# First-layer input, gate and convolution matrices as unsplit float32, and state space chunk 0 ahead of the convolution

## The chip, the cores and the metric

One NeuronCore of one Trainium2 chip runs the whole program. The metric is the device time of one execution in microseconds (us). Three runs of the kernel before took 3779.41, 3782.0 and 3783.74 us, median 3782.0.

## The reference

Three layers over 256 tokens of width 2048, in float32. The first layer, which the change touches, up to its mixture:

```
h = rmsnorm(x, norm_mix)
proj = h @ w_in                      # 2048 -> 2*1024 (conv) + 1024 (ssm) + 2*2048 (gates)
glu = a[:, :1024] * sigmoid(a[:, 1024:]);  y = causal depthwise conv(glu, 31 taps) + b
branch_conv = silu(layernorm(y)) @ conv_w_out
u = ssm_in;  states = scan(lam_bar, b_bar @ u);  y = Re(c @ states) + d * u
z = gelu(y);  branch_ssm = (z @ w_val) * sigmoid(z @ w_gate)
gates = sigmoid(gate_in + b_gate)
x = x + (gates0 * branch_conv + gates1 * branch_ssm) @ w_out
```

Behind it come a retrieval of expert rows (peer) in the same layer, a gated delta layer, an attention layer and a last norm.

## The kernel before

Activations lie with channels on the 128 partitions and the 256 tokens along the free axis. All big matrices are cut into 272 blocks of 128 x 2048 float32 (1 MB each), in the order in which they are used (`PLAN`). Blocks 0 to 7 are the state space input u; 8 to 23 the GLU value and gate columns (two value blocks, two gate blocks, four times); 24 to 39 the second branch's gates; 40 to 63 the first branch's gates and `conv_out` (four gate blocks, two `conv_out` blocks, four times); 64 to 79 (`B_VG` = 64) `w_val` and `w_gate`; then `w_out`, `w_q`, and, behind the peer stage, the later layers.

SyncE loads block n into one of five slots `w_raw` once block n-5 is done. Each block is multiplied in three passes of a reduced float32 type (`float32r`): ScalarE copies each quarter block into a high half (`w_hi`, `hi_quarter`), VectorE or GpSimd subtracts it from the raw quarter to get the low half (`w_lo`, `lo_quarter`; `pool_quarters(n)` says how many of the four are GpSimd's), and TensorE sums high x high, high x low and low x high (`passes`): 16 x 3 matmuls of 128 x 256 a block. The activations are split in the same way: h into `h_hi` and `h_lo` (`normalise`, `high_of_h`, `low_of_h`), the convolution's result into `conv_hi` and `conv_lo`. All small matmuls (sums over partitions, the state space's own) are plain float32.

The order of the work is a list made in Python and walked by every engine, each taking its own entries in order. `mix_order` makes that of blocks 8 to 63. `block_order` yields, for each quarter of a block, the split of the same quarter of block n+2 and the quarter's matmuls, and after every second quarter one step of a side list (`step`), two steps a block. The side list is `convolution()` and then `ssm()`:

- `convolution()`: for each of 8 channel groups c, 31 taps on VectorE (`taps`, in 4 parts; each tap a scalar-tensor-tensor instruction that adds to `conv`), held until GLU result c//2 is there. Then mean (TensorE sums, ScalarE, VectorE), square, and norm in two halves. In the sums TensorE waits for the last tap.
- `ssm()`: for each of 8 chunks c: `load_bc` (a DMA on ScalarE's queue), `phase_start` and `phase` on GpSimd (a table of cosines and sines, doubled in 8 steps from 1 to 256 columns), `ssm_bu` (TensorE, 8 calls into four PSUM banks), then on VectorE `ssm_c`, `ssm_turn`, `ssm_in`, `ssm_scan`, `ssm_back`, `ssm_state`; then `ssm_y` (TensorE waits for the state, VectorE adds the skip, ScalarE a Gelu). A chunk has nine steps. GpSimd makes the table of chunk 0 ahead of the list, and its `phase_start` for chunk 1 waits for the sums of squares of the convolution, because `phase1` shares memory with `glu`; from chunk 2 on it waits for the `back` step two chunks earlier.

PSUM banks 0 to 2 take the big products in turn, bank 3 the sums, 4 to 7 the state space. A GLU value bank comes free when VectorE has made the GLU product. All of a chunk's and the convolution's VectorE instructions stand in one queue with its low halves.

In the profile most instructions carry the line of a helper: L924 are the matmuls of blocks (`passes`), L929 all other float32 matmuls, L982 transposes, L1482 VectorE tensor-tensor, L1490 VectorE scalar-tensor-tensor, L1670 the scan, L2039 every ScalarE instruction, L2427 GpSimd tensor-tensor.

Of the kernel before, what the change touches and what calls it, by code (L numbers as in the profile page):

```python
# [8 lines left out]
F32R = mybir.dt.float32r  # L9
# [135 lines left out]

def lo_counts():

    on_dve, on_pool, d, g = [], [], 0, 0
    for n in range(B_END):
        g += pool_quarters(n)  # L150
        d += 4 - pool_quarters(n)
        on_dve.append(d)
        on_pool.append(g)
    return on_dve, on_pool
# [95 lines left out]
def mix_order():  # L250
# [24 lines left out]

    def ssm():
        yield ("load_bc", 0)
        yield None
        filling = iter(())
        for c in range(8):  # L280
            yield from filling
# [33 lines left out]

    def branches():
        yield from convolution()
        yield from ssm()

# [309 lines left out]
def build(nc, x, consts, params, weights, bcT, keysT, u_tab, v_tab, a_small, rel_rev, out):  # L629
# [29 lines left out]
    def Pm(name, k=0, n=1):  # L659
# [16 lines left out]
    glu = place("glu", 104, 8, T + TAPS - 1)  # L676
    conv_hi, conv_lo, conv = place("conv_hi", 185, 8, T, dtype=F32R), \
        place("conv_lo", 113, 8, T, dtype=F32R), place("conv", 113, 8, T)
# [93 lines left out]
    conv_pe = Steps([sem("conv_pe")], ["mean", "square"])  # L772
    conv_hi_ready, conv_lo_ready = sem("conv_hi_ready"), sem("conv_lo_ready")
    ssm_pe = Steps([sem("ssm_pe")], ["bu", "y"])
# [118 lines left out]
    def tensor():  # L893
# [14 lines left out]
        def take(n):  # L908
            pe.wait_ge(hi_ready, 4 * (n + 1))
            if LO_DVE[n]:  # L910
                pe.wait_ge(lo_dve, LO_DVE[n])
            if LO_POOL[n]:
                pe.wait_ge(lo_pool, LO_POOL[n])

        def halves_of(n):
            width = PLAN[n][3]
            return [v.rearrange("p (k n) -> p k n", n=width) for v in (w_hi[n % NHI], w_lo[n % NSLOT])]

        def passes(w, xs, out_, wk, xk, start, stop, weights_move=False):
            pairs = ((w[0], xs[0]), (w[0], xs[1]), (w[1], xs[0])) if not weights_move else \  # L920
                ((w[0], xs[0]), (w[1], xs[0]), (w[0], xs[1]))
            for i, (a, b) in enumerate(pairs):
                lhs, rhs = (wk(a), xk(b)) if not weights_move else (xk(b), wk(a))
                last = nc.tensor.matmul(out_, lhs, rhs, start=start and i == 0, stop=stop and i == 2,  # L924
                                        skip_group_check=True)
            return last
# [4 lines left out]
        def wait_h(use):  # L931

            def wait(k):
                g = k // 4
                pe.wait_ge(h_hi_ready, 4 * use + g + 1)
                if g % 2:
                    pe.wait_ge(h_lo_pool, 2 * use + g // 2 + 1)
                else:
                    pe.wait_ge(h_lo_dve, 2 * use + g // 2 + 1)
            return wait  # L940
# [60 lines left out]
        def wait_conv(k):  # L1001
            pe.wait_ge(conv_hi_ready, k // 4 + 1)
            pe.wait_ge(conv_lo_ready, k // 4 + 1)

        value_bank = [0]
        for what, *at in MIX:
            if what == "take":
                take(*at)
            elif what == "mm":
                n = at[0]  # L1010
                if PLAN[n][0] == "conv_out":
                    quarter(*at, n, wait_conv, (conv_hi, conv_lo), 8)
                else:
                    quarter(*at, n - n % 2, wait_h(0), (h_hi, h_lo), NCH)
            elif what == "value":
# [462 lines left out]
    def vector():  # L1478
# [13 lines left out]
        def lo_quarter(n, q):  # L1492

            if q < pool_quarters(n):
                return
            cols = slice(q * BLOCK // 4, (q + 1) * BLOCK // 4)
            dve.wait_ge(hi_ready, 4 * n + q + 1)
            tt(w_lo[n % NSLOT][:, cols], w_raw[n % NSLOT][:, cols], w_hi[n % NHI][:, cols],
               ALU.subtract).then_inc(lo_dve, 1)

        def normalise(use, src, gains, root):

            dve.wait_ge(root_ready, use + 1)
            nc.vector.reciprocal(root, root).then_inc(inverse_ready, 1)
            dve.wait_ge(inverse_ready, use + 1)
            for g in range(4):
                for c in range(4 * g, 4 * g + 4):
                    t = stt(h_raw[:, c, :], src[:, c, :], Pm(gains, c), root, ALU.mult, ALU.mult)
                t.then_inc(h_norm, 1)
                if g % 2 == 0:  # L1510
                    cs = slice(4 * g, 4 * g + 4)
                    dve.wait_ge(h_hi_ready, 4 * use + g + 1)
                    tt(h_lo[:, cs], h_raw[:, cs], h_hi[:, cs], ALU.subtract).then_inc(h_lo_dve, 1)
# [5 lines left out]
        for c2 in range(8):  # L1519
            dve.wait_ge(turned, c2 + 1)  # L1520
            nc.vector.tensor_copy(xT[:, 2 * c2:2 * c2 + 2, :],
                                  ps[:, c2 % 3, :].rearrange("p (h t) -> p h t", h=2)).then_inc(xT_ready, 1)
        for n in range(2):
            for q in range(4):
                lo_quarter(n, q)
        dve.wait_ge(params_loaded, 16)
# [64 lines left out]
        for what, *at in MIX:  # L1591
# [13 lines left out]
            elif what == "taps":  # L1605
                c, part = at
                for k in range(8 * part, min(8 * part + 8, TAPS)):
                    w = Pm("dw_w", k * 8 + c)
# [11 lines left out]
            elif what == "conv_norm":  # L1620
# [5 lines left out]
                for c in range(4 * half, 4 * half + 4):  # L1626
                    stt(conv[:, c, :], conv[:, c, :], Pm("ln_g", c), mean, ALU.mult, ALU.mult).then_inc(cd, 1)
                cs = slice(4 * half, 4 * half + 4)
                dve.wait_ge(conv_hi_ready, half + 1)
                tt(conv_lo[:, cs], conv[:, cs], conv_hi[:, cs], ALU.subtract).then_inc(conv_lo_ready, 1)  # L1630
            elif what == "ssm_c":
# [403 lines left out]
    def scalar():  # L2035
# [5 lines left out]
        def hi_quarter(n, q):  # L2041

            cols = slice(q * BLOCK // 4, (q + 1) * BLOCK // 4)
            act.wait_ge(slot_loaded[n % NSLOT], 16 * (n // NSLOT + 1))
            if n >= NHI:
                act.wait_ge(block_done, ended(n - NHI))
            fn(w_hi[n % NHI][:, cols], w_raw[n % NSLOT][:, cols], ACT.Copy).then_inc(hi_ready, 1)

# [28 lines left out]
        act.wait_ge(params_loaded, 16)  # L2077
        for n in range(2):
            for q in range(4):
                hi_quarter(n, q)  # L2080
        root_of(0, x_sq)
        high_of_h(0)

# [19 lines left out]
        for what, *at in MIX:  # L2103
# [21 lines left out]
            elif what == "conv_norm":  # L2125
# [7 lines left out]
                cs = slice(4 * half, 4 * half + 4)  # L2133
                act.wait_ge(*conv_act.of(0, ("silu", 4 * half + 3)))
                fn(conv_hi[:, cs], conv[:, cs], ACT.Copy).then_inc(conv_hi_ready, 1)
            elif what == "load_bc":
# [286 lines left out]
    def gpsimd():  # L2423
# [5 lines left out]
        def lo_quarter(n, q):  # L2429
            if q >= pool_quarters(n):  # L2430
                return
            cols = slice(q * BLOCK // 4, (q + 1) * BLOCK // 4)
            pool.wait_ge(hi_ready, 4 * n + q + 1)
            tt(w_lo[n % NSLOT][:, cols], w_raw[n % NSLOT][:, cols], w_hi[n % NHI][:, cols],
               ALU.subtract).then_inc(lo_pool, 1)

        def low_of_h(use):
            for g in (1, 3):
                cs = slice(4 * g, 4 * g + 4)
                pool.wait_ge(h_hi_ready, 4 * use + g + 1)  # L2440
                tt(h_lo[:, cs], h_raw[:, cs], h_hi[:, cs], ALU.subtract).then_inc(h_lo_pool, 1)

        for n in range(2):
            for q in range(4):
                lo_quarter(n, q)
        low_of_h(0)
        for what, *at in U:
            if what == "split":
                lo_quarter(*at)

# [251 lines left out]
```

## Time and profile before

| | us |
|---|---|
| median of 3 runs | 3782.0 |
| profiled execution | 3782.42 |
| its span, first to last instruction | 3781.1 |
| TensorE busy | 3095.7 (82%) |
| VectorE busy | 2269.5 (60%) |
| GpSimd busy | 1589.4 (42%) |
| ScalarE busy | 1144.9 (30%) |

The span is that of one execution. Times of rows count from its first instruction. PE is TensorE, PEld its weight load, DVE VectorE, ACT ScalarE, POOL GpSimd; PEclk is the granted TensorE clock as a share of 2.4 GHz. The ends of matmuls are modelled, their starts are not, so a price per matmul is read from start to start.

### The profile page before, as it was taken

How to read it: one execution, taken by the hardware profiler on the slowest of the kernel's cores; microseconds unless marked ns; L12 is line 12 of the kernel's file. 1: busy time of each engine (PE TensorE's matmuls, PEld its weight loads, DVE VectorE, ACT ScalarE, POOL GpSimd, SP SyncE). 2: the span in 40 equal slices, each digit the busy share in tenths (PEclk: the TensorE clock that was granted, in tenths of full speed). 3: DMA queues.
4: the chain of work that ended last, by engine and by line, in shares of the span. 5: the costliest groups of instructions: out<-in, count | busy, mean ns of one | idle time of the engine just before them, and what ended most of it. 6: DMA issues, size and time to landing. Idle time of an engine off the chain costs nothing.

```text
span 3781.1 us, 43340 instructions
## 1 busy us (share of the span) xinstructions
PE 3095.7 (82%) x17636; PEld 2426.7 (64%) x17636; DVE 2269.5 (60%) x3213; ACT 1144.9 (30%) x2181; POOL 1589.4 (42%) x1352
## 2 busy tenths in 40 slices
PE   6756767798777777778778888799888889899999
PEld 6756666698733333333333333798888878899997
DVE  4897777655566766555544443576555544565663
ACT  3323323344311111112000001444333333454553
POOL 1745999322355555555555553123222222221221
PEclk9878888899988898988888889799888889999999
DMA  4322333454599999999999998233222212444444
GB/s 167 125 89 95 109 106 105 146 177 145 201 368 402 400 399 396 404 412 376 422 421 422 422 421 351 76 129 107 95 88 86 86 66 102 166 161 163 159 154 145
DMA packets 118854, 837.99 MB, mean 222 GB/s; under 512 B 12928, under 2 KB 14976, under 8 KB 17920
## 3 DMA queue, kind: packets, MB, share of 16 engines
q0 software_dynamic: 73728, 536.90, 34.7%
q1 hardware_dynamic: 40320, 287.33, 21.4%
q10 hardware_dynamic: 4608, 10.99, 0.9%
q8 instruction: 140, 2.29, 0.2%
q14 instruction: 58, 0.48, 0.0%
HBM read 833.08 MB, written 2.10 MB: 221 GB/s over the span
## 4 chain that ended last, share of the span: by engine, by line
PE 55%; DMA 16%; DVE 13%; POOL 12%; ACT 3%; issue 2%; ACTq 0%; POOLq 0%; DVEq 0%
PE ps L924 33%; PE ps L929 22%; DMA v_buf<-v_tab,expert 15%; DVE conv L1490 5%; POOL phase L2427 4%; POOL u_buf L2519 3%; POOL w_lo L2427 3%; POOL phase_tmp L2427 2%; DVE u_buf L1788 2%; DVE qkv L1490 1%; DVE h_raw L1490 1%; DVE w_lo L1482 1%; DVE top_i L1728 1%; DVE top L1726 0%; DMA x_tok<-x 0%
## 5 line engine op out<-in xcount | busy, mean ns | idle before, releaser
L929 PE MATMUL ps<-v_buf,diag 128*128 128x512 f32 x2048 | 1019.1, 661 | 296.8 <-DMA v_buf<-v_tab,expert 270.7
L2427 POOL TENSOR_TENSOR w_lo<-w_raw,w_hi 128x512 fp32r<-128x512 f32 x356 | 503.6, 1426 | 1324.9 <-ACT w_hi L2039 1324.9
L929 PEld LDWEIGHTS ps<-v_buf,diag 128*128 128x128 f32 x2048 | 430.4, 213 | 874.1 <-issue 563.2
L924 PE MATMUL ps<-h_hi,w_hi 128*128 128x256 f32 x2944 | 874.6, 297 | 138.9 <-DVE glu L1482 66.0
L1482 DVE TENSOR_TENSOR w_lo<-w_raw,w_hi 128x512 fp32r<-128x512 f32 x732 | 638.4, 916 | 370.5 <-ACT w_hi L2039 370.2
L924 PE MATMUL ps<-h_lo,w_hi 128*128 128x256 f32 x2944 | 850.6, 289 | 0.0
L924 PE MATMUL ps<-h_hi,w_lo 128*128 128x256 f32 x2944 | 849.6, 289 | 0.0
L1788 DVE CUSTOM_DVE_ANT_0 u_buf<-u_buf,h_tok 128x2048 f32<-128x2048 f32 x256 | 578.6, 2289 | 292.1 <-DMA u_buf<-u_tab,expert 291.9
L2039 ACT ACTIVATE w_hi<-w_raw 128x512 fp32r<-128x512 f32 x1088 | 601.0, 620 | 389.3 <-PE ps L924 362.2
L924 PEld LDWEIGHTS ps<-h_hi,w_hi 128*128 128x128 f32 x2944 | 583.7, 198 | 157.0 <-issue 145.3
L924 PEld LDWEIGHTS ps<-h_lo,w_hi 128*128 128x128 f32 x2944 | 584.1, 198 | 5.8 <-issue 5.5
L924 PEld LDWEIGHTS ps<-h_hi,w_lo 128*128 128x128 f32 x2944 | 582.7, 198 | 0.0
L2519 POOL DMA_INDIRECT u_buf<-u_tab,expert x256 | 401.3, 1568 | 230.7 <-DVE dots L1788 162.8
L2531 POOL DMA_INDIRECT v_buf<-v_tab,expert x256 | 323.5, 1264 | 379.6 <-PE ps L929 352.7
L2039 ACT ACTIVATE coef<-dots 128x4 f32<-128x4 f32 x64 | 13.1, 205 | 865.5 <-DVE dots L1788 865.5
L929 PE MATMUL ps<-core,core 128*128 128x64 f32 (+1 forms) x1152 | 186.3, 321 | 57.9 <-ACT core L2039 37.6
L929 PEld LDWEIGHTS ps<-core,core 128*128 128x128 f32 x1152 | 173.0, 233 | 67.1 <-ACT core L2039 42.0
L1490 DVE SCALAR_TENSOR_TENSOR conv<-glu,par,conv 128x256 f32<-128x256 f32 x240 | 175.7, 732 | 8.6
L2039 ACT ACT_TABLE_LOAD x119 | 152.7, 1283 | 5.0 <-issue 2.9
L2427 POOL TENSOR_TENSOR core<-core,cst 128x512 f32<-128x512 f32 x64 | 92.5, 1449 | 107.1 <-PE ps L929 69.3
L1726 DVE MAX8 top<-scores 128x8 f32<-128x128 f32 x64 | 18.5, 290 | 181.3 <-ACT scores L2039 180.2
L1482 DVE TENSOR_TENSOR core<-core,ps 128x256 f32<-128x256 f32 (+1 forms) x104 | 44.2, 457 | 127.4 <-PE ps L929 126.0
(262 smaller groups left out, 4062.3 us busy)
## 6 DMA issues: line engine op xcount, KB each, us to landing
w_raw<-weights SPq DMA_DIRECT2D x272, 1024.0 KB, 4.8
u_buf<-u_tab,expert POOLq DMA_INDIRECT x256, 11.5
v_buf<-v_tab,expert POOLq DMA_INDIRECT x256, 12.1
x_tok<-x ACTq DMA_DIRECT2D x2, 1024.0 KB, 18.2
bc<-bcT ACTq DMA_DIRECT2D x8, 256.0 KB, 2.6
x_tok<-x ACTq DMA_DIRECT2D x1, 2048.0 KB, 7.9
hankel<-rel_rev ACTq DMA_DIRECT2D x1, 2048.0 KB, 9.7
out<-y SPq DMA_DIRECT2D x8, 256.0 KB, 4.5
```

The lines of the kernel that those rows point to most:

```text
L924: last = nc.tensor.matmul(out_, lhs, rhs, start=start and i == 0, stop=stop and i == 2, skip_group_check=True)
L929: return nc.tensor.matmul(out_, lhsT, rhs, start=start, stop=stop, skip_group_check=True)
L1482: return nc.vector.tensor_tensor(out_, a, b, op)
L1490: return nc.vector.scalar_tensor_tensor(out=out_, in0=a, scalar=s, in1=b, op0=op0, op1=op1)
L1726: nc.vector.max(out=o, in_=values).then_inc(rd, 1)
L1728: nc.vector.max_index(out=ix, in_max=o, in_values=values).then_inc(rd, 1)
L1788: nc.vector.tensor_tensor_reduce(out=u_buf[i], in0=u_buf[i], in1=h_tok[:, t, :], scale=1.0, scalar=0.0, op0=ALU.mult, op1=ALU.add, accum_o ...
L2039: return nc.scalar.activation(out_, a, func, **kw)
L2427: return nc.gpsimd.tensor_tensor(out_, a, b, op)
L2519: nc.gpsimd.indirect_dma_start(out=u_buf[i], out_offset=None, in_=u_tab, in_offset=bass.IndirectOffsetOnAxis(ap=expert[t][:, k:k + 1], axi ...
L2531: nc.gpsimd.indirect_dma_start(out=v_buf[i], out_offset=None, in_=v_tab, in_offset=bass.IndirectOffsetOnAxis(ap=expert[t][:, k:k + 1], axi ...
```

## The change

Blocks 0 to 63 (`whole(n)`) are no longer split: TensorE multiplies the raw float32 slot by `h_raw` (or by `conv`) in one float32 matmul per 128 x 128 piece, waiting only for the slot's load, `h_norm` and the convolution's silu. Their high and low halves, those of the first layer's h and of the convolution's result are left out on ScalarE, VectorE and GpSimd. The split buffers are counted by `NTH_SPLIT` from block 64 on. In the side list, chunk 0 of the state space comes ahead of the convolution, the others behind it, and the taps stand in 5 parts of at most 7. `phase1` moves to memory that `h_hi` no longer needs, and the wait of `phase_start` for the sums of squares goes; `sig` and `mean` move to the place of `conv_hi`. Blocks from 64 on are computed as before.

```diff
+def whole(n):
+    return n < B_VG
+SPLIT = [n for n in range(B_END) if not whole(n)]
+NTH_SPLIT = {n: i for i, n in enumerate(SPLIT)}
 def pool_quarters(n):
-    if 10 <= n < 14:
+    if whole(n):
         return 0
-    if 14 <= n < 32:
-        return 4
-    if 32 <= n < 66:
+    if n < 66:
         return 2
     return 1
...
 def block_order(n, limit, every, count, side):
-        if n + 2 < limit:
+        if n + 2 < limit and not whole(n + 2):
             yield ("split", n + 2, q)
...
-            for part in range(4):
+            for part in range(5):
                 yield ("taps", c, part)
-                if part < 3:
+                if part < 4:
                     yield None
...
     def branches():
+        yield from ssm(range(1))
         yield from convolution()
-        yield from ssm()
+        yield from ssm(range(1, 8))
...
-    sig, mean = place("sig", 161, 2, T), place("mean", 163, T)
+    sig, mean = place("sig", 185, 2, T), place("mean", 187, T)
-    phase = [place("phase0", 153, 2, 4, T), place("phase1", 104, 2, 4, T)]
+    phase = [place("phase0", 153, 2, 4, T), place("phase1", 64, 2, 4, T)]
...
         def take(n):
-            pe.wait_ge(hi_ready, 4 * (n + 1))
+            if whole(n):
+                pe.wait_ge(slot_loaded[n % NSLOT], 16 * (n // NSLOT + 1))
+                return
+            pe.wait_ge(hi_ready, 4 * (NTH_SPLIT[n] + 1))
...
         def halves_of(n):
+            if whole(n):
+                return [w_raw[n % NSLOT].rearrange("p (k n) -> p k n", n=width)]
...
         def passes(w, xs, out_, wk, xk, start, stop, weights_move=False):
+            if len(w) == 1:
+                pairs = ((w[0], xs[0]),)
...
-                quarter(*at, B_U, wait_h(0), (h_hi, h_lo), NCH)
+                quarter(*at, B_U, wait_h(0), (h_raw,), NCH)
...
-                    quarter(*at, n, wait_conv, (conv_hi, conv_lo), 8)
+                    quarter(*at, n, wait_conv, (conv,), 8)
...
         act.wait_ge(params_loaded, 16)
-        for n in range(2):
-            for q in range(4):
-                hi_quarter(n, q)
         root_of(0, x_sq)
-        high_of_h(0)
...
             elif what == "phase_start":
                 c, = at
-                pool.wait_ge(*conv_pe.of(0, "square"))
                 pool.wait_ge(phase_ready, c)
```

## Rows read from the trace of the kernel before

**Rows 1.** Busy time by stretch: us, PE, PEld, DVE, ACT, POOL, PEclk, DMA share, GB/s.
```profile
121.30:312.70 191.40, 98.63 (x732) 97.73 (x731) 182.61 (x251) 35.27 (x66) 96.40 (x70) 0.75 0.24 88
...
341.30:700.50 359.20, 244.02 (x1888) 226.59 (x1888) 265.30 (x262) 110.75 (x192) 328.58 (x422) 0.82 0.30 105
700.50:1000.00 299.50, 288.07 (x2327) 286.17 (x2328) 162.06 (x228) 132.16 (x238) 64.51 (x47) 0.97 0.46 161
```
**Rows 2.** The chain of waits over the first 1000 us, shares by line.
```profile
by line: PE ps L924 33.8%; DVE conv L1490 18.0%; POOL phase L2427 15.0%; POOL w_lo L2427 10.2%; POOL phase_tmp L2427 6.1%; PE ps L929 3.7%; issue 1.7%; DMA x_tok<-x 1.5%; DVE work L1482 1.4%; DVE h_raw L1490 1.3%; DVE w_lo L1482 0.7%; DVE h
```
**Rows 3.** Waits, 341.3 to 700.5 us: total us, times, longest.
```profile
DVE work L1482 <- POOL phase L2427: 65.1, 7, 12.4
```
**Rows 4.** Timeline of the start: start, us, engine, line, instruction, count, idle before.
```profile
30.73 1.13 PE L929 MATMUL ps<-x_sq,cst 128*128 128x256 f32 x4 [0.56 <-ACT x_sq L2039]
...
36.35 0.47 ACT L2039 ACTIVATE x_sq<-ps,par 128x256 f32<-128x256 f32 x1
...
39.08 1.67 DVE L1490 SCALAR_TENSOR_TENSOR h_raw<-xT,par,x_sq 128x256 f32<-128x256 f32 x4
...
43.24 0.55 PE L924 MATMUL ps<-h_hi,w_hi 128*128 128x256 f32 x1 [11.38 <-DVE h_lo L1482]
```
**Rows 5.** Float32 sums and a block: chain, timeline, weight loads by group (busy, mean ns).
```profile
312.74 5.19 PE ps L929 x16
317.93 5.75 PE ps L924 x48
...
323.52 3.62 PE L929 MATMUL ps<-conv_sq,cst 128*128 128x256 f32 x16
...
L929 PEld LDWEIGHTS ps<-conv_sq,cst 128*128 128x128 f32 x16 | 3.0, 190 | 0.4
```
**Rows 6.** Timeline at the end of the u blocks and the first phase instruction.
```profile
96.83 0.60 ACT L2039 ACTIVATE uT<-ps 128x512 f32<-128x512 f32 x1 [3.50 <-PE ps L924]
...
101.63 0.22 POOL L2461 COPY phase<-disc 128x4 f32<-128x4 f32 x1 [8.49 <-DVE disc L1487]
```
**Rows 7.** Taps by group from 300 and 130 us; GpSimd's timeline beside the second.
```profile
L1490 DVE SCALAR_TENSOR_TENSOR conv<-glu,par,conv 128x256 f32<-128x256 f32 x24 | 11.6, 485 | 0.9
...
L1490 DVE SCALAR_TENSOR_TENSOR conv<-glu,par,conv 128x256 f32<-128x256 f32 x25 | 34.8, 1391 | 0.9
...
130.14 35.53 POOL L2427 TENSOR_TENSOR w_lo<-w_raw,w_hi 128x512 fp32r<-128x512 f32 x25
```
**Rows 8.** VectorE's timeline: chunk 0, and the turns of chunks 1 and 7.
```profile
349.56 4.48 DVE L1482 TENSOR_TENSOR work<-ps,phase 128x2048 f32<-128x2048 f32 x2
...
356.38 1.29 DVE L1482 TENSOR_TENSOR w_lo<-w_raw,w_hi 128x512 fp32r<-128x512 f32 x2
...
362.29 3.43 DVE L1482 TENSOR_TENSOR w_lo<-w_raw,w_hi 128x512 fp32r<-128x512 f32 x2
...
370.32 2.40 DVE L1482 TENSOR_TENSOR work<-work 128x1024 f32<-128x1024 f32 x2
...
394.87 4.49 DVE L1482 TENSOR_TENSOR work<-ps,phase 128x2048 f32<-128x2048 f32 x2 [10.61 <-POOL phase L2427]
...
672.78 4.49 DVE L1482 TENSOR_TENSOR work<-ps,phase 128x2048 f32<-128x2048 f32 x2 [12.38 <-POOL phase L2427]
```
**Rows 9.** GpSimd's timeline: a small phase step, the 64 column step, low halves.
```profile
397.55 0.38 POOL L2427 TENSOR_TENSOR phase<-phase 128x4 f32<-128x4 f32 x2
...
651.85 0.55 POOL L2427 TENSOR_TENSOR phase<-phase 128x64 f32<-128x64 f32 x2
...
653.55 2.56 POOL L2427 TENSOR_TENSOR w_lo<-w_raw,w_hi 128x512 fp32r<-128x512 f32 x2
```
**Rows 10.** TensorE's timeline: a chunk's output matmuls and the next chunk's input matmuls.
```profile
421.56 1.94 PE L929 MATMUL ps<-work,cnew 128*32 128x256 f32 x16 [9.73 <-DVE work L1482]
...
427.17 1.15 PE L929 MATMUL ps<-uT,bc 32*128 32x256 f32 x16
```
**Rows 11.** TensorE's timeline: the first matmul of block 64.
```profile
700.54 0.55 PE L924 MATMUL ps<-z_hi,w_hi 128*128 128x256 f32 x1 [3.48 <-DVE z_lo L1482]
```

More of the change, by code:

```diff
@@ L149, in lo_counts @@
     for n in range(B_END):
-        g += pool_quarters(n)
-        d += 4 - pool_quarters(n)
+        if not whole(n):
+            g += pool_quarters(n)
+            d += 4 - pool_quarters(n)
         on_dve.append(d)
@@ L274, in fill, with ssm @@
             yield ("phase", c, n)
[L276 to L280, printed above, removed]
+    filling = iter(())
+    def ssm(chunks):
+        nonlocal filling
+        if 0 in chunks:
+            yield ("load_bc", 0)
+            yield None
+        for c in chunks:
             yield from filling
@@ L916, in halves_of @@
             width = PLAN[n][3]
-            return [v.rearrange("p (k n) -> p k n", n=width) for v in (w_hi[n % NHI], w_lo[n % NSLOT])]
+            if whole(n):
+                return [w_raw[n % NSLOT].rearrange("p (k n) -> p k n", n=width)]
+            return [v.rearrange("p (k n) -> p k n", n=width) for v in (w_hi[NTH_SPLIT[n] % NHI], w_lo[n % NSLOT])]
         def passes(w, xs, out_, wk, xk, start, stop, weights_move=False):
-            pairs = ((w[0], xs[0]), (w[0], xs[1]), (w[1], xs[0])) if not weights_move else \
-                ((w[0], xs[0]), (w[1], xs[0]), (w[0], xs[1]))
+            if len(w) == 1:
+                pairs = ((w[0], xs[0]),)
+            elif weights_move:
+                pairs = ((w[0], xs[0]), (w[1], xs[0]), (w[0], xs[1]))
+            else:
+                pairs = ((w[0], xs[0]), (w[0], xs[1]), (w[1], xs[0]))
             for i, (a, b) in enumerate(pairs):
                 lhs, rhs = (wk(a), xk(b)) if not weights_move else (xk(b), wk(a))
-                last = nc.tensor.matmul(out_, lhs, rhs, start=start and i == 0, stop=stop and i == 2,
+                last = nc.tensor.matmul(out_, lhs, rhs, start=start and i == 0, stop=stop and i == len(pairs) - 1,
                                         skip_group_check=True)
@@ L1011, in tensor @@
                 if PLAN[n][0] == "conv_out":
-                    quarter(*at, n, wait_conv, (conv_hi, conv_lo), 8)
+                    quarter(*at, n, wait_conv, (conv,), 8)
                 else:
-                    quarter(*at, n - n % 2, wait_h(0), (h_hi, h_lo), NCH)
+                    quarter(*at, n - n % 2, wait_h(0), (h_raw,), NCH)
             elif what == "value":
@@ L1496, in lo_quarter @@
             cols = slice(q * BLOCK // 4, (q + 1) * BLOCK // 4)
-            dve.wait_ge(hi_ready, 4 * n + q + 1)
-            tt(w_lo[n % NSLOT][:, cols], w_raw[n % NSLOT][:, cols], w_hi[n % NHI][:, cols],
+            dve.wait_ge(hi_ready, 4 * NTH_SPLIT[n] + q + 1)
+            tt(w_lo[n % NSLOT][:, cols], w_raw[n % NSLOT][:, cols], w_hi[NTH_SPLIT[n] % NHI][:, cols],
                ALU.subtract).then_inc(lo_dve, 1)
@@ L1509, in normalise @@
                 t.then_inc(h_norm, 1)
-                if g % 2 == 0:
+                if use and g % 2 == 0:
                     cs = slice(4 * g, 4 * g + 4)
-                    dve.wait_ge(h_hi_ready, 4 * use + g + 1)
+                    dve.wait_ge(h_hi_ready, 4 * (use - 1) + g + 1)
                     tt(h_lo[:, cs], h_raw[:, cs], h_hi[:, cs], ALU.subtract).then_inc(h_lo_dve, 1)
@@ L1606, in vector @@
                 c, part = at
-                for k in range(8 * part, min(8 * part + 8, TAPS)):
+                for k in range(7 * part, min(7 * part + 7, TAPS)):
                     w = Pm("dw_w", k * 8 + c)
@@ L2044, in hi_quarter @@
             act.wait_ge(slot_loaded[n % NSLOT], 16 * (n // NSLOT + 1))
-            if n >= NHI:
-                act.wait_ge(block_done, ended(n - NHI))
-            fn(w_hi[n % NHI][:, cols], w_raw[n % NSLOT][:, cols], ACT.Copy).then_inc(hi_ready, 1)
+            i = NTH_SPLIT[n]
+            if i >= NHI:
+                act.wait_ge(block_done, ended(SPLIT[i - NHI]))
+            fn(w_hi[i % NHI][:, cols], w_raw[n % NSLOT][:, cols], ACT.Copy).then_inc(hi_ready, 1)
         def acc_of(held):
@@ L2432, in lo_quarter @@
             cols = slice(q * BLOCK // 4, (q + 1) * BLOCK // 4)
-            pool.wait_ge(hi_ready, 4 * n + q + 1)
-            tt(w_lo[n % NSLOT][:, cols], w_raw[n % NSLOT][:, cols], w_hi[n % NHI][:, cols],
+            pool.wait_ge(hi_ready, 4 * NTH_SPLIT[n] + q + 1)
+            tt(w_lo[n % NSLOT][:, cols], w_raw[n % NSLOT][:, cols], w_hi[NTH_SPLIT[n] % NHI][:, cols],
                ALU.subtract).then_inc(lo_pool, 1)
@@ L2439, in low_of_h @@
                 cs = slice(4 * g, 4 * g + 4)
-                pool.wait_ge(h_hi_ready, 4 * use + g + 1)
+                pool.wait_ge(h_hi_ready, 4 * (use - 1) + g + 1)
                 tt(h_lo[:, cs], h_raw[:, cs], h_hi[:, cs], ALU.subtract).then_inc(h_lo_pool, 1)
[L2443 to L2449, printed above, removed]
         (dt_, r_, th, n_, s_, c_, k_re, k_im, m2, tmp) = (disc[:, i, :] for i in range(10))
```

25 lines of the change are left out of this document (8 added, 17 removed).

## The prediction

> **What bounds the kernel now.** I read the stages first, by busy time and clock per stretch, then the chain of waits, then the waits of the slow stretch. The change touches only what ends where the value and gate matrices (blocks 64 on) begin, at 700.54 us [rows 11], so the question is when that instruction starts afterwards. Until then no engine is bound throughout. From 121 to 313 us VectorE is busy 182.6 of 191.4 us, TensorE half of it at a mean clock of 0.75; from 341 to 700 us GpSimd is busy 328.6 of 359.2 us, TensorE 244 [rows 1]. The chain shows the same order: 18.0% of the first 1000 us goes to the convolution's taps on VectorE, some 31% to GpSimd's phase tables and low halves, 33.8% to TensorE [rows 2]. In the second stretch VectorE waits 65.1 us for GpSimd's phases [rows 3]. So the engines that make the splits are the bound, and TensorE, which the change loads more, has room there.
>
> **The change part by part.** *Removed:* for 64 blocks 256 high halves on ScalarE and 256 low halves (by the block rule 146 on GpSimd, 110 on VectorE), the halves of h and of the convolution's result, and 64 x 48 = 3072 matmuls in the reduced type. *Added:* 64 x 16 float32 matmuls of 128x256, each two instructions, as the convolution's sums show (8 calls, 16 records). *Moved:* chunk 0's 10 steps (two bc loads on ScalarE's queue, 32 matmul records, 21 VectorE instructions, a Gelu) ahead of the taps; on GpSimd the phases of chunk 1 no longer wait for the convolution.
>
> *A block on TensorE.* Today it takes 5.75 us at full clock. The float32 stream of the squares, fresh weights loaded for every instruction, has 16 instructions in 3.62 us of which the last is 0.38 us long: 0.216 us from start to start, so 32 x 0.216 = 6.9 us a block [rows 5]. Bounds: 5.75 us below; above, a weight load that nothing hides, 190 ns each [rows 5], 6.9 + 32 x 0.19 = 13 us. I take 6.9, the same shape and type in the same array.
>
> The Trainium skill ("TensorE: Matmul & The Clock Gate", Weight-path perf modes) speaks against the change here: the fast weight load is not had by FP32 weights, and its LDWEIGHTS section gives columns / 1.2 ns, an estimated 107 ns for 128. Exposed, that would be 3.4 us a block and would eat the gain; the pitch of 0.216 us agrees with loads that stay hidden.
>
> *Start.* The sums of squares end at 31.86 us, but the root comes at 36.35 us, behind eight high halves of blocks 0 and 1; TensorE starts at 43.24 us, after the first h group's halves too [rows 4]. Without them: root at 31.9, the h instructions 2.73 us later at 34.6 and four of them in 1.67 us as now [rows 4]: first matmul at 36.3 us. A table load that isn't ahead of the root would add up to 1.3. Eight blocks of 6.9 us, and 2 us for a cold clock (the mean matmuls, starting cold, took 5.19 us where 3.45 is the warm price, rows 5): the u blocks end at 93.5, now 96.8 [rows 6]. The early start is nearly all paid back by the dearer block.
>
> *Chunk 0.* GpSimd's first phase instruction comes 4.8 us after ScalarE's last u copy [rows 6], so at 98.4. Phase tables take 28.5 us now (101.63 to 130.14, rows 6, 7) beside VectorE's low halves. Alone: steps of 64 to 512 columns run from 651.85 to VectorE's turn at 672.78 [rows 8] less two pairs of low halves at 2.56 us, 15.8; the four smaller ones some 1.2 each, three pairs of 0.38 and gaps [rows 9]: 21 us, ready at 119.5. VectorE then does turn, in, scan, back and state: 349.56 to 372.72 less the low halves' 1.29 and 3.43 = 18.5 us [rows 8], 0.7 for the first GLU product and 5 (0 to 14, one short GpSimd instruction ahead of each of 14) for phase table 1 beside it: 143.7. The output matmuls take 1.94 [rows 10] and the skip add 0.5: taps start at 146.3, now 121.3. Nothing covers this delay of 25 us. TensorE, 5 blocks on at about 130, waits too.
>
> *Taps.* 24 taps ran in 11.6 + 0.9 us where GpSimd was idle, 0.52 each; 25 took 34.8 us while GpSimd ran 25 low halves without a gap [rows 7]. 248 x 0.52 and three GLU products: 130.4 us. GpSimd has only the tail of phase table 1 and table 2 beside them, 20 to 34 us of work. In the row, VectorE lost 22 of 35.5 us; phase instructions are mostly shorter. I take 16, bounds 0 and 34. Taps end at 292.7, now 312.7. TensorE has run ahead to the middle of block 29 by then: the last GLU product lies 79 taps (41 us) ahead of the end and frees the bank for block 26, and 3.5 blocks from there are 24 us, so it is waiting (about 14 us). Today it stands at the middle of block 27.
>
> The Trainium skill ("SBUF — State Buffer", on the shared port pair) has VectorE instructions with two SBUF inputs and GpSimd ones excluding each other, the loser fully blocked. By that the taps would pay up to the whole 34 us, 18 more than I take; the direction is borne out by the row, a tap of 1.39 us against 0.485 us alone.
>
> *From there TensorE is the bound.* Steps are handed out two a block: mean in block 29, chunk 1's input matmuls in the middle of block 31, nine steps a chunk, chunk 7's output in the middle of block 62. So: mean matmuls 5.19 (cold), 34.5 blocks x 6.9 = 238.0, square matmuls 3.45, seven times 1.15 + 1.94 [rows 10] = 21.6, and 2.1 for the last gated product and z's low half ahead of block 64: 270.4. A chunk is 4.5 x 6.9 + 3.1 = 34.1 us of TensorE. VectorE needs 18.5 us and some contention between input and output matmuls, where TensorE has 4 blocks = 27.6: hidden, with 4 to 9 us to spare; with that cover gone it costs the excess, seven times. GpSimd: a chunk takes (672.78 - 394.87) / 6 = 46.3 us now [rows 8], with ten low halves of 1.28 to 1.42 us among them; without those at most 33, below 34.1, and tables 1 and 2 are made already. What is late next is thus TensorE itself.
>
> **Sum.** 292.7 + 270.4 = 563.1 against 700.5: 137.4 us less. Behind it nothing differs. The profiled execution took 3782.4 us (span 3781.1), the median of the runs is 3782.0, so 3782.4 - 137.4 = 3645.
>
> **Rivals.**
> *GpSimd keeps the pace of the chunks.* For: 91% busy there, and each VectorE instruction with two inputs in its way. The square matmuls end at 308.3, and some 30 us on (an estimate: ten for the norm, four for C, sixteen of the 18.5 for turn to back) chunk 1's back step lets table 3 start, at 338.6; five tables (3 to 7) at the full 46.3 us, chunk 7's 25.4, 1.5 blocks 10.4 and 2.1 give 608: 3690. It decides from 37.3 us a table. Against: the ten low halves go.
> *The taps stay slow.* At the present 191 us for the stage they end at 337.7, 45 us later: 3690. Against: GpSimd has 96.4 us of work in that stretch now [rows 1] and 20 to 34 afterwards.
> *On the other side: the weight load of float32 is not hidden* where each load brings new data. A block is 13 us: 8 x 6.1 = 49 later at the u blocks, 16.5 x 13 = 214 instead of 146 in the taps' stage, 34.5 x 6.1 = 210 behind: 3645 + 327 = 3972. For: each record of a load lasts 190 ns. The rule cited above points this way. Against: the 0.216 us pitch with as many loads [rows 5]. It makes the kernel slower once a block costs over 10.1 us (137 us over 42.5 blocks), 0.316 us an instruction.
> *The u blocks and chunk 0 cost more, the rest less:* a smaller matter of 10 to 20 us either way, inside the range.
>
> **How the numbers follow.** Forecast 0.72; GpSimd's pace or slow taps 0.18 together (halfway outcomes are likelier than the ends); better than forecast by over 20 us 0.06; unhidden loads or another loss 0.04, of which 0.03 end slower. What a measurement of this kernel can tell from no change is about 0.2%, 7.6 us. Below, taps without any contention give 3629, and a few us of start 3622; above I go to the two rivals' 3690. Faster 0.96, same 0.01, slower 0.03.
>
> **What would show it.** Records of h_raw by w_raw at 0.216 us pitch and granted clock 1.0 from the mean matmuls on; the first at about 36 us; taps between 146 and 293 us at a mean near 0.59 us; TensorE almost without a gap from 293 to 563 with chunks 34 us apart; GpSimd idle between table 2 and table 3. It is wrong if TensorE waits at the chunks' output matmuls for VectorE, if a block takes over 7.5 us warm, or if blocks from 64 on take longer than now.

## The result, and the profile after

The changed kernel takes 3626.7 us, the median of four runs (3625.70 to 3632.84); the kernel before took 3780.7 beside it (four runs, 3778.43 to 3783.74). The ratio is 0.9596, 95% interval 0.9579 to 0.9612: 4.0% faster. The forecast of 3645 was 18 us too slow; the time lies near the low end of the range (3622 to 3690). The profiled execution took 3626.4 us, its span is 3625.1.

Busy time by stretch first, columns as in [rows 1], with cuts where the changed kernel's stages now end: u blocks, chunk 0, taps, the stretch from the mean matmuls to block 64, and what follows (PEclk, the granted clock, is the third number from the end).

```profile
38.07:94.98 56.91, 56.91 (x257) 49.82 (x257) 4.61 (x12) 1.79 (x3) 0.00 (x0) 0.97 0.35 130
94.98:143.66 48.68, 38.43 (x194) 32.03 (x193) 26.53 (x51) 7.13 (x10) 41.35 (x92) 0.89 0.39 141
143.66:284.07 140.41, 117.80 (x528) 102.13 (x526) 131.93 (x252) 5.17 (x9) 33.60 (x59) 0.94 0.34 120
284.22:550.34 266.12, 264.11 (x1361) 223.56 (x1361) 179.97 (x185) 49.30 (x76) 120.38 (x255) 0.99 0.42 150
550.34:1000.00 449.66, 388.35 (x2655) 338.08 (x2656) 256.56 (x429) 154.09 (x286) 137.79 (x100) 0.92 0.59 226
```

The fourth row answers to the second of [rows 1]: TensorE is busy in 264.1 of 266.1 us at a clock of 0.99, where it had 244 of 359, and GpSimd falls from 328.6 to 120.4 us. In the third row VectorE is still the bound, busy in 131.9 of 140.4 us.

The chain of waits over the first 1000 us (shares by line) answers to [rows 2]: the blocks' passes (now L943) rise from 33.8 to 56.5%, the taps (L1511) fall from 18.0 to 12.8%, and GpSimd's phases from 15.0 to 1.4%.

```profile
by line: PE ps L943 56.5%; DVE conv L1511 12.8%; PE ps L948 10.5%; DVE u_buf L1804 2.4%; DMA v_buf<-v_tab,expert 2.1%; issue 1.9%; POOL u_buf L2520 1.8%; DMA x_tok<-x 1.5%; POOL phase L2437 1.4%; DVE work L1503 1.2%; DVE h_raw L1511 0.8%; P
```

The same chain from 284 us, its pieces in order of time (start, us, what). Mean matmuls, a block, square matmuls, a block, then chunk after chunk: output matmuls 1.00, half a block 3.65, input matmuls 1.08, four blocks 27.82. That is 33.55 us a chunk, and nothing stands between the pieces.

```profile
283.59 0.50 DVE conv L1511
284.08 0.14 issue
284.22 5.08 PE ps L948 x16
289.30 6.91 PE ps L943 x32
296.20 3.45 PE ps L948 x16
299.66 6.91 PE ps L943 x32
306.56 1.07 PE ps L948 x16
307.64 27.82 PE ps L943 x128
335.46 1.00 PE ps L948 x16
336.46 3.65 PE ps L943 x16
340.12 1.08 PE ps L948 x16
341.19 27.82 PE ps L943 x128
```

The waits before block 64 (us in all, times, longest). VectorE waited seven times for a phase table, 65.1 us [rows 3]; it does so once, for table 0. TensorE waits 16.2 us for the last tap and 10.2 for chunk 0's state.

```profile
DVE work L1503 <- POOL phase L2437: 16.3, 1, 16.3
...
PE ps L948 <- DVE conv L1511: 16.2, 1, 16.2
...
PE ps L948 <- DVE work L1503: 10.2, 1, 10.2
```

Block 64 on TensorE's timeline starts at 550.34 us, 150.2 ahead of [rows 11]:

```profile
550.34 0.35 PE L943 MATMUL ps<-z_hi,w_hi 128*128 128x256 f32 x1 [2.01 <-DVE z_lo L1503]
```

### The profile page after: what moved, and what is told of

It is laid out like the page before. It is cut to its first block, busy times and chain, and to the rows that moved or that the text cites. A ratio compares the mean times of both kernels' runs of the same rounds, so it can differ in the third digit from the quotient of the medians.

```text
span 3625.1 us, 40667 instructions
## 1 busy us (share of the span) xinstructions
PE 3136.3 (87%) x16612; PEld 2415.4 (67%) x16612; DVE 2100.7 (58%) x3099; ACT 1001.2 (28%) x1919; POOL 1307.0 (36%) x1204
## 4 chain that ended last, share of the span: by engine, by line
PE 64%; DMA 16%; DVE 12%; POOL 4%; ACT 2%; issue 2%; ACTq 0%; DVEq 0%; POOLq 0%
PE ps L943 40%; PE ps L948 23%; DMA v_buf<-v_tab,expert 15%; DVE conv L1511 4%; POOL u_buf L2520 3%; DVE u_buf L1804 2%; DVE qkv L1511 1%; DVE top_i L1744 1%; DVE h_raw L1511 1%; DVE w_lo L1503 0%; DVE top L1742 0%; DMA x_tok<-x 0%; ACT core L2055 0%; POOL phase L2437 0%; DVE work L1503 0%
## 5 line engine op out<-in xcount | busy, mean ns | idle before, releaser
L2437 POOL TENSOR_TENSOR w_lo<-w_raw,w_hi 128x512 fp32r<-128x512 f32 x210 | 279.8, 1333 | 1183.0 <-ACT w_hi L2055 1183.0
L943 PE MATMUL ps<-h_hi,w_hi 128*128 128x256 f32 x2048 | 602.9, 294 | 27.9 <-DVE h_lo L1503 13.1
L943 PE MATMUL ps<-h_hi,w_lo 128*128 128x256 f32 x2048 | 583.5, 285 | 0.0
L943 PE MATMUL ps<-h_lo,w_hi 128*128 128x256 f32 x2048 | 583.4, 285 | 0.0
L2055 ACT ACTIVATE w_hi<-w_raw 128x512 fp32r<-128x512 f32 x832 | 460.7, 619 | 187.2 <-PE ps L943 160.1
L943 PEld LDWEIGHTS ps<-h_hi,w_hi 128*128 128x128 f32 x2048 | 396.9, 194 | 35.8 <-issue 30.3
L943 PE MATMUL ps<-h_raw,w_raw 128*128 128x256 f32 x1792 | 396.8, 383 | 12.1 <-DVE glu L1503 6.5
L943 PEld LDWEIGHTS ps<-h_lo,w_hi 128*128 128x128 f32 x2048 | 397.1, 194 | 5.7 <-issue 5.5
L943 PEld LDWEIGHTS ps<-h_hi,w_lo 128*128 128x128 f32 x2048 | 396.5, 194 | 0.0
L943 PEld LDWEIGHTS ps<-h_raw,w_raw 128*128 128x128 f32 x1792 | 342.8, 192 | 65.5 <-issue 18.4
L1511 DVE SCALAR_TENSOR_TENSOR conv<-glu,par,conv 128x256 f32<-128x256 f32 x240 | 127.6, 532 | 8.5
```

What stands on the lines that cost most here:

```text
L1511: return nc.vector.scalar_tensor_tensor(out=out_, in0=a, scalar=s, in1=b, op0=op0, op1=op1)
L2055: return nc.scalar.activation(out_, a, func, **kw)
L2437: return nc.gpsimd.tensor_tensor(out_, a, b, op)
```

## The experiments

Unless it is said otherwise, an edit is made to the changed kernel, and times stand beside its 3626.7.

**The unsplit blocks without the move** (all chunks behind the convolution):

```diff
-        yield from ssm(range(1))
         yield from convolution()
-        yield from ssm(range(1, 8))
+        yield from ssm(range(8))
```

> The change without its second half: blocks 0 to 63 unsplit, but all eight chunks of the state space behind the convolution. Theory (unsplit blocks took the low halves off VectorE and GpSimd, TensorE is the bound behind the taps, and the move of chunk 0 only fits the steps to the blocks): taps start near 126 us and end near 262 instead of 284, but chunk 7 no longer fits beside the blocks and its tail of some 20 us is exposed; block 64 starts at about 556 (550.3 with the move), time about 3632. Rival A (the move is a main part of the gain, a chunk of 34 us less behind the taps): about 3660. Rival B (the move costs, since it delays the taps): about 3610.

Measured 3634.85 (3633.97 to 3636.67), ratio to the kernel before 0.9607 (0.9591 to 0.9623). Of the gain of 154 us the move thus brings 4 (by the ratios, whose intervals overlap) to 8 (by the medians), little beside the rest and by the ratios not clear of noise; at block 64 it is 7.4 in the profiled executions. The taps run from 124.4 to 260.0 us, the mean matmuls start 24.1 us sooner than with the move, and the stretch from there to block 64 is 31.5 us longer; block 64 starts at 557.74. Most of that lies at chunk 7, whose output comes 20 us after the last block. GpSimd's timeline first: its table's last steps stand behind low halves of block 64 that wait 28.35 us for ScalarE's high half (in the chain, that high half comes behind chunk 6's output). Then TensorE's:

```profile
521.06 2.96 POOL L2436 TENSOR_TENSOR w_lo<-w_raw,w_hi 128x512 fp32r<-128x512 f32 x2 [28.35 <-ACT w_hi L2054]
...
528.70 2.55 POOL L2436 TENSOR_TENSOR phase<-phase,phase_tmp 128x512 f32<-128x512 f32 x2
```
```profile
552.33 1.93 PE L947 MATMUL ps<-work,cnew 128*32 128x256 f32 x16 [19.73 <-DVE work L1502]
```

**The move without the unsplit blocks** (an edit to the kernel before; the taps stay in their 4 parts, `sig` and `mean` are laid elsewhere, and GpSimd's table 1 still waits for the sums of squares, since its memory is still that of the GLU result; cut here):

```diff
...
     def branches():
+        yield from ssm(range(1))
         yield from convolution()
-        yield from ssm()
+        yield from ssm(range(1, 8))
...
```

> The kernel before with the move alone: splits kept, chunk 0 ahead of the convolution (sig and mean laid elsewhere); table 1 still starts behind the convolution's sums of squares, since its memory is that of the GLU result. Theory (the move is worth nothing by itself: GpSimd sets the chunks, and its table 1 starts no earlier): taps start some 35 us later, chunk 1's turn comes 25 to 35 us later than at 394.87, block 64 later by the same: 3805 to 3815. Rival (one chunk less behind the convolution is worth its 46 us wherever the splits are): 3750 or less.

Measured 3798.14 (3794.41 to 3799.39), ratio 1.0039 (1.0024 to 1.0055): slower by some 15 us, less than expected and far from the rival. The taps end at 336.08 (before: 312.7), block 64 starts at 719.98, 19.4 us late. The theory had the slower time right, but not its path: chunk 1's turn, at 387.85 us, comes 7 us sooner than in the kernel before (394.87) and not 25 to 35 later. It has waited 19.17 us for table 1, and from there the chunks keep GpSimd's pace of some 46.6 us, so that chunk 7's output comes at 694.57, where it came at 695.12. TensorE's order, though, has that output three and a half blocks earlier: 21.48 us of blocks are left behind it, where before block 64 came next. VectorE's timeline, TensorE's, TensorE's of the kernel before, and the chain of the edited kernel:

```profile
387.85 4.49 DVE L1490 TENSOR_TENSOR work<-ps,phase 128x2048 f32<-128x2048 f32 x2 [19.17 <-POOL phase L2435]
```
```profile
694.57 1.94 PE L937 MATMUL ps<-work,cnew 128*32 128x256 f32 x16 [9.26 <-DVE work L1490]
```
```profile
695.12 1.93 PE L929 MATMUL ps<-work,cnew 128*32 128x256 f32 x16 [22.85 <-DVE work L1482]
```
```profile
696.51 21.48 PE ps L932 x168
```

So the two parts are not additive: the move loses 15 us by itself, with table 1 held back, and loses nothing (by the medians it gains up to 8 us) where the blocks are whole and table 1 has memory of its own. What the move alone would do with table 1 early was not run.

**Is VectorE's part of a chunk hidden behind TensorE?**

```diff
+                    to = 32 if c else T
-                            B[:, plane, i, :], wide(r_[:, 4 * c + i:4 * c + i + 1], [P, T]), A[:, plane, i, :], 0.0,
+                            B[:, plane, i, 0:to], wide(r_[:, 4 * c + i:4 * c + i + 1], [P, to]), A[:, plane, i, 0:to], 0.0,
```

> The changed kernel with the scans of chunks 1 to 7 over the first 32 tokens only (the others left out): 8 scans of 0.59 us shrink to some 0.15, 3.6 us less of VectorE a chunk. Theory (TensorE is the bound from the mean matmuls on): chunks stay 33.55 us apart, block 64 still at 550 within 1 us, time unchanged at 3626. Rival (VectorE's chain, or the port that it shares with GpSimd, sets the chunks): 7 x 3.6 = 25 us less, 3601.

One run: 3630.0. Block 64 starts at 550.54 (550.34 without the edit) and the chunks stay 33.55 us apart, though the seven chunks' scans take 12.8 us instead of 39.7. VectorE's part of a chunk is hidden; the rival falls. The 3.4 us more in the time arise behind block 64.

**How much of the taps is on the path?**

```diff
-                        stt(conv[:, c, :], src, w, conv[:, c, :], ALU.mult, ALU.add).then_inc(cd, 1)
+                        to = 32 if k >= 8 else T
+                        stt(conv[:, c, 0:to], src[:, 0:to], w, conv[:, c, 0:to], ALU.mult, ALU.add).then_inc(cd, 1)
```

> The changed kernel with taps 8 to 30 of each channel group over the first 32 tokens only (the others left out): 184 instructions of 0.52 us shrink to some 0.28, about 44 us less of VectorE. Theory: the taps bind only until TensorE reaches the mean matmuls at 264.4 us; the 19.8 us of its wait and some 2 us of cold clock go, no more: block 64 at about 528, time about 3604. Rival (the taps' time is on the chain as a whole): 44 us less, 3582.

One run: 3604.85. The taps end 35.3 us sooner, at 248.80, and block 64 starts 26.4 sooner, at 523.93. TensorE's timeline shows the mean matmuls at 259.27 with no wait, warm, in 3.62 us:

```profile
259.27 3.62 PE L948 MATMUL ps<-conv,cst 128*128 128x256 f32 x16
```

TensorE's own work sets 259.3 us as the floor: only its wait (with two of 3.7 and 2.8 us for a bank, ahead of blocks 22 and 26) and the cold starts behind the waits were to be had. In the time, 21.9 of the 26.4 us are left; it is a single run.

**What do tables 1 and 2 cost the taps?** Table 2 held until the last tap, then both held:

```diff
                 pool.wait_ge(phase_ready, c)
+                if c == 2:
+                    pool.wait_ge(*conv_dve.of(0, ("tap", 7, TAPS - 1)))
```

> The changed kernel with GpSimd's table 2 held until the last tap, so that only the tail of table 1 lies beside taps. Theory (taps and GpSimd's instructions exclude each other while both read two operands): taps end some 5 to 7 us earlier, near 278; the chunks stay 33.55 us apart, since table 2 is ready before chunk 2's turn; time about 3620. Rival A (table 2 costs the taps nothing, the rest above 0.515 us a tap comes from table 1): 3626. Rival B (table 2 then comes late for chunk 2): 3630 or more.

```diff
                 c, = at
+                if c == 1:
+                    pool.wait_ge(*conv_dve.of(0, ("tap", 7, TAPS - 1)))
                 pool.wait_ge(phase_ready, c)
```

> The changed kernel with GpSimd's tables 1 and 2 both held until the last tap, so that nothing of GpSimd lies beside chunk 0 or the taps. Theory (the whole excess of the taps' stage over 0.52 us a tap, some 10 us, and 2 to 4 us of chunk 0 are GpSimd's company): chunk 0's state 2 to 4 us earlier, taps 130 to 131 us long and ending near 271; table 1 takes some 22 us from there and is ready at about 294, in time for chunk 1's turn near 300; chunks 33.55 us apart; block 64 at 536 to 540, time about 3612. Rival A (the excess is the instructions' own): taps as in the run with table 2 late, 134 us, and 3618. Rival B (table 1 comes too late for chunk 1, and table 2 for chunk 2): 3620 or more.

The tap's group (busy, mean ns) of the changed kernel, of table 2 held, of both held:

```profile
L1511 DVE SCALAR_TENSOR_TENSOR conv<-glu,par,conv 128x256 f32<-128x256 f32 x240 | 127.6, 532 | 8.5
```
```profile
L1511 DVE SCALAR_TENSOR_TENSOR conv<-glu,par,conv 128x256 f32<-128x256 f32 x240 | 121.5, 506 | 8.5
```
```profile
L1511 DVE SCALAR_TENSOR_TENSOR conv<-glu,par,conv 128x256 f32<-128x256 f32 x240 | 116.4, 485 | 8.5
```

Table 2 held: 3618.29 (3615.68 to 3621.93), as the theory had it. The taps end at 277.88 instead of 284.07, block 64 starts 6.0 us sooner, and nothing is late for it. Both held: the taps run at the bare 485 ns and end at 273.25, 10.8 us sooner; block 64 starts at 541.10, 9.2 sooner, with no wait at the outputs of chunks 1 to 7. The 1.6 us between the two lie in the mean matmuls, which took 6.67 us at a granted clock of 0.55 (5.08 at 0.72 in the changed kernel). Yet the time is 3620.2 (3618.79 to 3621.47), no better than with table 2 alone: the theory's 3612 is missed. The profiled executions differ by 3.2 us at block 64 in favour of holding both, and by 1.1 us against it at the end; of the 4.3 us between, where the two kernels have the same instructions, 1.5 lie in blocks 64 to 79, whose first 11.6 us run at a granted clock of 0.85 with both held and of 1.00 with table 2 alone. The rest was not found, and the four runs of one kernel differ by up to 7 us. So the price of the tables is shown in the taps (6.2 and 4.6 us), that of table 1 in the time is not.

**Can chunks be packed closer?** Six tap parts put the mean one step per channel later against the blocks; and four of the blocks behind it hand out steps twice as densely:

```diff
-            for part in range(5):
+            for part in range(6):
...
-                for k in range(7 * part, min(7 * part + 7, TAPS)):
+                for k in range(6 * part, min(6 * part + 6, TAPS)):
...
-            yield from block_order(n, limit, 2, count, step)
+            yield from block_order(n, limit, 1 if q in (1, 2) else 2, count, step)
```

> The changed kernel with the taps handed out in 6 parts of at most 6 (the mean matmuls come 4 blocks later, in block 33), and the steps beside the conv_out blocks of the second and third group handed out at twice the rate so that chunk 7 still fits. Theory (TensorE waits 19.8 us for the last tap and starts cold behind it, and is the bound from there on): the wait goes, block 64 starts at about 530, time about 3606. Rival (the denser steps make TensorE wait for VectorE's state at the outputs of two or three chunks, 5 to 8 us each): 3612 to 3622.

3623.82 (3620.91 to 3625.36): the rival's story. TensorE no longer waits at the mean (286.96, 3.45 us), but where the steps are denser it catches up with VectorE, which has less time there than it needs between input and output matmuls, and waits for it:

```profile
PE ps L948 <- DVE work L1503: 18.5, 2, 12.0
```

The next edit keeps the six parts and takes one of nine steps from every chunk instead, so that a chunk's output and the next one's input go out together, still four blocks apart:

```diff
             yield ("ssm_y", c)
             yield from some()
-            yield None
+            if c in (0, 7):
+                yield None
```

> The changed kernel with the taps in 6 parts and, instead of denser steps beside conv_out blocks, each chunk's output and the next chunk's input matmuls in one step (8 steps a chunk, still 4 blocks from input to output). Theory: TensorE's 19.8 us in front of the mean matmuls and its cold start go, and it does not wait at the outputs (chunks about 30.1 us apart, VectorE needs some 25); chunk 7's output falls to the middle of block 63, which exposes 3 to 5 us of tail: block 64 at about 532, time about 3608. Rival (chunks of 30 us are too short for VectorE and GpSimd, TensorE waits at the outputs as with denser steps): 3618 to 3625.

3604.53 (3601.19 to 3606.40), ratio to the kernel before 0.9527 (0.9514 to 0.9540): the expected 3608 was close, and it beats both kernels. In the chain a chunk is now four blocks and both small sums, 29.9 us, where TensorE doesn't wait; from 430 us on VectorE stands in the chain, and chunks are 31.5 to 32.6 us apart:

```profile
308.70 27.82 PE ps L944 x128
336.52 2.08 PE ps L949 x32
338.60 27.82 PE ps L944 x128
...
432.60 4.49 DVE work L1504 x2
...
440.12 9.63 DVE work L1687 x8
...
458.76 2.15 PE ps L949 x32
```

Chunk 0's output one block later as well, so that TensorE doesn't wait 10.2 us there:

```diff
+            if c == 0:
+                yield None
+                yield None
             yield ("ssm_y", c)
```

> As the run before, and chunk 0's output matmuls one block later in TensorE's order, where it waited 10.2 us for chunk 0's state. Theory: that wait goes too (and about 1 us of cold clock), but the tail behind block 63 grows by the half block of 3.5 us and more: block 64 at about 525 to 530, time about 3603. Rival (the tail eats it): 3608 or more.

3604.10 (3599.41 to 3605.86): the same as without it. Block 64 starts at 528.27 against 528.82. The wait shrank and moved: at chunk 0 TensorE waits 3.3 us instead of 10.3, but between 284 and 570 us 8.1 us in three places for VectorE instead of 4.5 in two.

**Is the float32 block too dear for TensorE, now that it is the bound?** The eight blocks that multiply the convolution's result are split again, at 5.75 us instead of 6.91, and so is that result, by ScalarE and VectorE (cut here):

```diff
-    return n < B_VG
+    return n < B_VG and PLAN[n][0] != "conv_out"
...
```

> The changed kernel with the 8 conv_out blocks split into halves again (three reduced passes, 5.75 us instead of 6.91), the other 56 unsplit. Theory (TensorE is the bound there, and the other engines have room for 32 high and 32 low halves): 8 x 1.16 = 9.3 us less, block 64 at 541, time about 3617. Rival (the low halves bring back waits, through the port that VectorE and GpSimd share or through GpSimd's order): 0 to 15 us more than that, 3617 to 3632.

3646.3 (3640.15 to 3649.45): 20 us slower where 9 us faster were expected; block 64 starts 18.2 us late. The rival had named GpSimd's order, at 15 us at most. GpSimd's timeline shows it: it takes its entries in order, and low halves stand in the middle of table 4; they wait 21.11 us for ScalarE's high halves. These in turn stand in ScalarE's order behind a gate's activation that waits 12.17 us for TensorE (ScalarE's timeline). The table, started at 363.24, ends at 421.0 and not some 23 us after its start; VectorE waits for it, and TensorE for VectorE.

```profile
367.58 0.37 POOL L2450 TENSOR_TENSOR phase<-phase,phase_tmp 128x8 f32<-128x8 f32 x2
389.06 2.96 POOL L2450 TENSOR_TENSOR w_lo<-w_raw,w_hi 128x512 fp32r<-128x512 f32 x2 [21.11 <-ACT w_hi L2063]
...
418.50 2.50 POOL L2450 TENSOR_TENSOR phase<-phase,phase_tmp 128x512 f32<-128x512 f32 x2
```
```profile
387.63 0.84 ACT L2063 ACTIVATE gates<-ps,par 128x256 f32<-128x256 f32 x2 [12.17 <-PE ps L945]
388.36 4.26 ACT L2063 ACTIVATE w_hi<-w_raw 128x512 fp32r<-128x512 f32 x8
```

The same together with the six parts and denser steps:

> Both edits together: 6 parts of taps and the 8 conv_out blocks split. Theory: the two gains add, 20 + 9: time about 3597. Rival: in the two groups with denser steps TensorE now also has shorter blocks, so that it waits there for VectorE, and half of the second gain is lost: about 3602 to 3608.

3643.41 (3641.34 to 3648.69), missed in the same way by 46 us: TensorE waits 41.4 us for VectorE between 284 and 570 us.

The split blocks once more, with all their low halves on VectorE, which takes GpSimd's queue out of it:

```diff
+    if n < B_VG:
+        return 0
     if n < 66:
         return 2
```

> The changed kernel with the 8 conv_out blocks split again and all their low halves on VectorE, none on GpSimd. Theory (with low halves in GpSimd's queue, its tables stood behind high halves that ScalarE makes only as TensorE comes along: table 4 ended at 421 instead of 382): tables are early again, block 64 at 541 to 550, time 3617 to 3627. Rival (the port shared by VectorE and GpSimd, or VectorE's load, was the cause): 3640 or more.

3642.56 (3636.64 to 3643.79): the theory's 3617 to 3627 is missed, and the time is the rival's. The tables are early again (table 4 ends at 387.67), as the theory had it, and block 64 starts 5.4 us sooner than with GpSimd's halves, but still 12.7 late; in the times the two runs don't differ clear of noise. Now VectorE, in whose queue the halves stand, waits for ScalarE, and TensorE for VectorE:

```profile
DVE w_lo L1508 <- ACT w_hi L2065: 18.0, 6, 6.2
PE ps L952 <- DVE work L1508: 14.8, 5, 5.6
```

GpSimd's queue was thus a part only. How the rest divides between VectorE's waits in its queue, its added work (the rival) and the later end of the last chunk was not measured apart.

## Why the prediction was right, and where it was off

**The mechanism** held: up to the mean matmuls chunk 0 and then the taps on VectorE still set the pace, as predicted, but without low halves beside them; behind that, with the halves gone, tables and chunks no longer do, and TensorE is the bound. The short scans and the short taps show this from two sides. That the blocks and not the order bring the gain is shown by the two halves of the change run alone. Which of the engines that made the halves weighed most was not measured apart.

**A block on TensorE**: 6.91 us, as taken from the squares, a pitch of 6.91 / 32 = 0.216 us. The upper bound of 13 us is out: in the u blocks the weight loads are busy for 49.8 us and the matmuls for 56.9 of the same 56.9 us (the first row above), so the loads lie beside the matmuls and not ahead of them. The Trainium skill ("TensorE: Matmul & The Clock Gate", Weight-path perf modes) denies FP32 weights the fast load; no run here has one to compare, and the ordinary loads fit beside the matmuls.

**Start**: first matmul 38.07 us against 36.3. The 1.3 us named as possible is there: a table load stands ahead of the root, which so comes at 33.86 us (ScalarE's timeline). The other 0.5 us is not traced further.

```profile
32.56 1.28 ACT L2055 ACT_TABLE_LOAD   x1 [1.07 <-PE ps L948]
33.86 0.47 ACT L2055 ACTIVATE x_sq<-ps,par 128x256 f32<-128x256 f32 x1
```

**Chunk 0**: table 0 was ready at 121.0 (119.5 predicted, the late start carried on), and VectorE's part ended 2.6 us sooner than predicted, at 141.1. The 5 us allowed for table 1 beside it was the mis-sized term: turn to back took 19.4 us without the GLU product, 0.9 over the 18.5. It was GpSimd that paid, as its rows below show.

**Taps**: 140.4 us long against 146.4. Without any table beside them they took 129.1 (144.16 to 273.25), where 130.4 was predicted, so the 16 us of contention was the mis-sized term: 11.3, beside 33.6 us of GpSimd's work. The Trainium skill ("SBUF — State Buffer", SBUF: two separate sides) has the loser fully blocked for a whole instruction; that the taps lose by GpSimd's work agrees with it, but the 34 us that the prediction worked out from it as an upper end is not reached: VectorE lost a third of the time that GpSimd worked. TensorE's wait ahead of the mean was 16.2 us, and 6.5 more went to banks. The prediction's own terms give 41 - 24 = 17 for that wait, not 14; two more of its sums are off by little (taps start at 146.1 and not 146.3, and take 131.0 and not 130.4), and the forecast moves by less than 1 us with them.

**From the mean to block 64**: 266.1 us against 270.4. The mis-sized term is a chunk's small sums: input and output matmuls cost 33.55 - 4.5 x 6.91 = 2.46 us, not 1.15 + 1.94 = 3.1, since the output matmuls ran close behind a block, 1.00 us at a granted clock of 1.00 (335.46 to 336.46), where [rows 10] had them after a wait, 1.94 us at 0.50, the 1.2 GHz level. Seven times 0.64 is 4.5 us.

**Behind block 64** the prediction has "nothing differs"; the profiled execution gains 5.8 us there. Of these, 1.9 lie in blocks 64 to 79: behind a wait of 3.48 us, and chunk 7's output at 0.50, their first 11 us used to run at a granted clock of 0.81, partly at 1.2 GHz; now, behind blocks at 1.00 and a wait of 2.01 us, they start at 1.00, the 2.4 GHz level. That start is not assured: with both tables held, the same blocks at 1.00 and the same wait of 2.01 us were followed by 0.85. Why is open, so the 1.9 us may be luck. Windows of the kernel before, of the changed one and of that with both tables held, columns as in [rows 1]:

```profile
700.54:712.00 11.46, 11.46 (x80) 11.46 (x81) 6.85 (x8) 3.81 (x8) 3.29 (x2) 0.81 0.60 234
```
```profile
550.34:562.00 11.66, 11.66 (x97) 11.66 (x98) 6.06 (x8) 2.19 (x4) 1.30 (x1) 1.00 0.40 154
```
```profile
541.10:552.70 11.60, 11.60 (x84) 11.60 (x85) 6.05 (x8) 2.19 (x4) 1.30 (x1) 0.85 0.44 168
```

The other 3.9 us lie in later stages and are no more than the 7 us by which the runs of the kernel differ; they stay open. The sum closes: taps' end 8.6 us sooner than predicted, mean to block 64 4.3 less, 5.8 behind it, 18.7 in all. The first two are terms of the forecast that were taken too high; the 5.8 us were not forecast at all.

**The rivals**: GpSimd's pace falls: its tables 3 to 7 take 22.6 to 26.5 us each, and it is idle from 178.8 to 324.2 us, between tables 2 and 3. Slow taps fall, with 532 ns a tap. The unhidden load falls with the block's time.

## What to carry to other kernels

Price a change of arithmetic by the engine that prepares the operands: three passes with split operands were 17% cheaper on TensorE than one float32 matmul and still cost some 149 us (by the ratio without the move), because ScalarE, VectorE and GpSimd made the halves, in queues that held other work too. Once such work is off an engine, a little of it put back can cost more than all it saves, if it stands in an in-order queue behind something that the bound engine paces. A reorder that loses alone (here 15 us) need not lose together with the edit that frees its engine, so try the parts apart and together; and after a gain look at the spacing of the steps again, which here gave another 22 us.

## What the runs showed of the hardware that was not expected

Who pays when VectorE and GpSimd work side by side isn't fixed. While VectorE did chunk 0 it lost 0.9 us, and GpSimd's table 1 took 32.0 us and table 0, alone, 21.0. GpSimd's timeline shows the same pair of 128 column steps at 0.76 us in table 0, at 3.07 beside VectorE, and a 512 column pair beside taps nearly undisturbed (2.29 against 2.04), where it was the taps that were stretched, to 563 ns in the median of 44 (by tile: shortest, median, longest ns):

```profile
107.97 0.76 POOL L2437 TENSOR_TENSOR phase<-phase 128x128 f32<-128x128 f32 x2
...
114.38 2.04 POOL L2437 TENSOR_TENSOR phase<-phase 128x512 f32<-128x512 f32 x2
...
132.77 3.07 POOL L2437 TENSOR_TENSOR phase<-phase 128x128 f32<-128x128 f32 x2
...
145.60 2.29 POOL L2437 TENSOR_TENSOR phase<-phase 128x512 f32<-128x512 f32 x2
```
```profile
L1511 DVE SCALAR_TENSOR_TENSOR conv<-glu,par,conv x44: 483/563/1373, 144.1 to 178.2; 128x256 f32<-128x256 f32 x44
L1511 DVE SCALAR_TENSOR_TENSOR conv<-glu,par,conv x197: 474/485/887, 178.2 to 283.6; 128x256 f32<-128x256 f32 x197
```

The other fact was forecast from the squares and is now seen in all blocks: a float32 128x256 matmul with fresh weights costs only 20% more than three matmuls in the reduced type: 0.432 us (two records at 0.216) against 3 x 0.120, from blocks of 6.91 and 5.75 us.
